# The order of the down projection's pairs, and the place where the fifth gate-up block is turned

**Profile.** How to read it: one execution, slowest core, us unless ns; L and a number is a source line. 1 busy time by engine, 2 the same in 40 slices (tenths; PEclk the granted TensorE clock), 3 DMA queues, 4 the chain that set the end, 5 groups by cost and what they waited for, 6 DMA issues and landing times.

```text
span 427.0 us, 5232 instructions; the slowest of 8 cores (422.7 to 427.0 us)
## 1 busy us (share of the span) xinstructions
PE 410.1 (96%) x1962; PEld 340.5 (80%) x1962; DVE 307.3 (72%) x336; ACT 242.3 (57%) x268; POOL 9.2 (2%) x24
## 2 busy tenths in 40 slices
PE   8899999999999999998999999999999999999793
PEld 7687888878888898886888888898888788897582
DVE  2793845546769947789798445384889999878893
ACT  3966310535568824784555135445779687777750
POOL 2000210000000001000000000000000000000000
PEclk9899999999999999999999999999999999999998
DMA  7784151356758517776475053587999999999911
GB/s 184 235 224 147 51 148 50 93 204 197 220 173 246 181 67 191 271 231 193 151 210 184 1 196 149 196 271 263 300 341 335 337 320 332 339 331 316 348 60 50
DMA packets 25000, 88.97 MB, mean 208 GB/s; under 512 B 2960, under 2 KB 3216, under 8 KB 24976
## 3 DMA queue, kind: packets, MB, share of 16 engines
q1 hardware_dynamic: 23904, 85.47, 62.4%
q0 software_dynamic: 928, 3.15, 2.7%
q10 hardware_dynamic: 144, 0.02, 0.0%
HBM read 88.10 MB, written 0.53 MB: 208 GB/s over the span
## 4 chain that ended last, share of the span: by engine, by line
PE 80%; DMA 7%; DVE 6%; ACT 3%; issue 3%; SPq 0%; ACTq 0%
PE proj L1382 12%; PE proj L1384 12%; PE proj L1386 12%; PE proj L1331 5%; PE proj L1333 5%; PE proj L1335 4%; DMA late_raw<-w_stream 4%; PE proj L1260 3%; PE proj L1261 3%; PE proj L1262 3%; PE ps_b L1424 3%; DMA raw<-x_t 2%; PE ps_a L1260 2%; PE ps_b L1262 2%; PE ps_b L1261 2%
## 5 line engine op out<-in xcount | busy, mean ns | idle before, releaser
L761 DVE TENSOR_TENSOR w_lo<-raw,w_hi 128x1024 fp32r<-128x1024 f32 (+1 forms) x78 | 93.6, 1215 | 55.3 <-ACT w_hi L505 55.3
L505 ACT CAST w_hi<-raw 128x1024 fp32r<-128x1024 f32 (+1 forms) x78 | 80.8, 1043 | 92.4 <-PE proj L1386 37.5
L761 DVE TENSOR_TENSOR late_split<-late_raw,late_split 128x1024 fp32r<-128x1024 f32 x33 | 39.9, 1220 | 0.0
L505 ACT CAST late_split<-late_raw 128x1024 fp32r<-128x1024 f32 x33 | 34.4, 1050 | 7.4 <-DMA late_raw<-w_stream 7.3
L1331 PE MATMUL proj<-h_hi,w_hi 128*128 128x512 f32 x112 | 35.9, 402 | 0.0
L1333 PE MATMUL proj<-h_lo,w_hi 128*128 128x512 f32 x112 | 35.0, 394 | 0.0
L1335 PE MATMUL proj<-h_hi,w_lo 128*128 128x512 f32 x112 | 34.6, 390 | 0.0
L1382 PE MATMUL proj<-w_hi,h_hi 128*128 128x512 f32 x96 | 30.2, 395 | 1.6 <-DVE w_lo L761 1.6
L761 DVE TENSOR_TENSOR late_split<-late_raw,w_hi 128x1024 fp32r<-128x1024 f32 x22 | 26.8, 1220 | 4.4 <-ACT w_hi L505 4.3
L1384 PE MATMUL proj<-w_lo,h_hi 128*128 128x512 f32 x96 | 29.7, 390 | 0.0
L1386 PE MATMUL proj<-w_hi,h_lo 128*128 128x512 f32 x96 | 29.6, 390 | 0.0
(11 more groups left out here) (255 smaller groups left out, 814.8 us busy)
## 6 DMA issues: line engine op xcount, KB each, us to landing
raw<-w_stream SPq DMA_DIRECT2D x97, 512.0 KB, 4.9
late_raw<-w_stream SPq DMA_DIRECT2D x55, 512.0 KB, 8.9
raw<-x_t SPq DMA_DIRECT2D x8, 512.0 KB, 5.0
raw<-w_stream SPq DMA_DIRECT2D x2, 384.0 KB, 9.9
spatial<-w_spatial POOLq DMA_DIRECT2D x1, 512.0 KB, 5.3
hgrn_g<-rows POOLq DMA_DIRECT2D x1, 512.0 KB, 5.9
mixed<-rows POOLq DMA_DIRECT2D x1, 512.0 KB, 6.6
ln_b<-rows POOLq DMA_DIRECT2D x1, 512.0 KB, 7.7
```

The costliest lines, as they stand in the source:

```text
L505: nc.scalar.copy(hi[:, cols], src[:, cols]).then_inc(w_hi_ready, 1)
L761: nc.vector.tensor_tensor(lo[:, rest], src[:, rest], f32(hi[:, rest]), ALU.subtract).then_inc(w_lo_ready, 1)
```

**Old kernel.**

| | us |
|---|---|
| time before, median of 3 runs | 434.82 |
| the three runs | 434.82, 477.39, 431.61 |
| time of the profiled execution | 428.68 |
| its span on the slowest core | 427.0 |
| TensorE busy with matmuls | 410.1 (96%) |
| VectorE busy | 307.3 (72%) |
| ScalarE busy | 242.3 (57%) |
| share of TensorE in the chain that ended last | 80% |

**Reference program.**

```python
# ... two gated branches, merged and projected, give x ...
h = rms_norm(x, norm_ffn_g[l])
gu = jnp.einsum('bsd,df->bsf', h, w_gate_up[l])          # 1024 -> 2 * 2816
gate, up = jnp.split(gu, [D_FF], axis=-1)
x = x + jnp.einsum('bsf,fd->bsd', jax.nn.silu(gate) * up, w_down[l])   # 2816 -> 1024
return rms_norm(x, norm_final_g)
```

**Modification.** The down projection's list of pairs is put in another order. Before, all eleven pairs of the first half came ahead of the eleven of the second. Now ten pairs of the first half come first, then four of the second, then the first half's last pair, then the other seven of the second. The addition to the residual for the first half follows its last pair, which is now the fifteenth step. In `act_steps` the fifth block, which was turned behind the last step of the sixth gate-up block and split at the second down step, is turned behind the second down step and split at the third. The sixth block keeps its places (steps 1, 7 and 8 of the down projection). The weights are laid out in the order of the steps, as before.

```diff
-    "down": [(half, pair) for half in range(2) for pair in range(FC // 2)],
+
+    "down": [(0, pair) for pair in range(FC // 2 - 1)] + [(1, pair) for pair in range(4)] + [(0, FC // 2 - 1)]
+    + [(1, pair) for pair in range(4, FC // 2)],
 }
+LEFT_DOWN = PAIRS["down"].index((0, FC // 2 - 1))
...
-    return [(after, 0), (after, 6), (after, 7)] if n > 7 else [(after, 0), (after, n - 1), ("down", 1)]
+    return [(after, 0), (after, 6), (after, 7)] if n > 7 else [(after, 0), ("down", 1), ("down", 2)]
...
             def add_ffn(b):
-                dve.wait_ge(tiles_done, done("down", FC // 2 * (b + 1) - 1))
+                dve.wait_ge(tiles_done, done("down", FC - 1 if b else LEFT_DOWN))
...
-                elif at == ("down", FC // 2):
+                elif at == ("down", LEFT_DOWN + 1):
                     add_ffn(0)
                     row_stats(0, x2_ready, 1)
```

**Effect.** The edit saved 0.50% of the run time.

| | before | after |
|---|---|---|
| median of 12 runs, us | 432.15 | 429.76 |
| ratio of after to before | | 0.9950, 95% interval 0.9931 to 0.9968 |
| profiled execution, us | 428.68 | 428.81 |
| its span, us | 427.0 | 427.1 |

The kernel is faster by half a per cent: 0.0050 x 432.15 is 2.2 us, with the interval from 1.4 to 3.0 us. (One run on each side that fell into a state with a lower granted clock is left out of the ratio.) The two profiled executions show the same span, so the gain has to be read in the stretch that was changed.

The account below looks back on a forecast made before the run. TensorE was taken to set the time to the end, so the change is worth the waits removed less those made: about 1.7 us below 433.2 us gives 431.5 us, range 427.5 to 435.5.

Parts of the forecast that it names:

- one wait of TensorE: Before the eleventh down pair, which needs the last gate-up block split: a 2.2 us wait that should vanish.
- 1.7 us and not 2.8: At the eleventh pair's gap: VectorE's next weight split ends near 404.7, so 1.7 us are won, not 2.8.
- some 0.5 us of wait: At the eighth down pair: weight splits slip about a microsecond behind the fifth block, so TensorE may wait this long.
- A wait that did not simply vanish: At the fifth block's turn: its 0.6 us wait, with the input long ready behind the second down pair.

**Why the prediction was right.**

The main cause of the gain is one wait of TensorE, and it went. In the kernel before, TensorE stood still for 2.24 us at the eleventh of the 22 down pairs, which reads the last gate-up block; after the change the eleventh pair runs without a wait, on all eight cores, and the only wait behind it on the slowest core is 0.25 us. With the new order of pairs alone, the fifth block's turn left where it was, the kernel took 0.9955 (0.9939 to 0.9971) of the time before, the same as the whole change with 0.9950 (0.9931 to 0.9968).

- Why the wait was there: the prediction said that ScalarE reaches the last block's copy only behind weight casts that wait for DMA. That held. With the old order kept and the last block merely split two steps earlier, the wait fell to 0.51 us, now for the pair's own weights, and the time to 0.9955 (0.9934 to 0.9977).
- Why 1.7 us and not 2.8 (the two waits of 2.2 and 0.6 us together): the prediction said that VectorE, which works in order, stands at the block's low part and splits no weights meanwhile, so that the thirteenth pair then waits for its weights. That held too. In the kernel before, the high part of the thirteenth tile was cast at 396.76 us, yet VectorE split it only at 403.29, behind the block for which it stood idle 2.06 us. After the change that split ended at 406.25 and the pair started at 406.35. From the start of the block's low part to the end of the last product the time went from 17.17 to 15.54 us, by 1.63 us, where 1.7 was forecast. (In another place the prediction says that the four pairs that fill the gap have their weights split already; that was so for the first two of them only, which is why the third waits.) The Trainium skill, in "PSUM — Partial Sum Buffer", section "Engine vs sequencer instructions", says that the queues of ScalarE, VectorE and GpSimd are strict FIFO; this trace agrees, with the 2.06 us of idle time ahead of a split whose input lay ready.
- The measured gain is 2.2 us, with an interval from 1.4 to 3.0. 1.63 us lies inside it, but so do the whole wait of 2.24 and the 2.8 that the prediction rejected, so the time of the kernel does not tell these apart; the 1.63 rests on the trace, where all eight cores after the change show 15.53 or 15.54 us from the low part to the last product. Whether the rest is scatter or a small share of the turn isn't settled: with the later turn alone the kernel took 0.9983 (0.9963 to 1.0003) of the time before, which doesn't exclude zero, and from the low part to the last product it took 17.16 us, as before.
- A term that was too large: some 0.5 us of wait was thought possible at the eighth pair, because the fifth block's copy moves behind a cast that waits for DMA. On the slowest core no such wait showed: the copy did move behind that cast, but the weight split that the eighth pair needs still ended at 398.74 us, ahead of the pair's first product at 399.02. On three other cores the eighth pair did wait for that split, 0.17 to 0.37 us. The term was not in the sum.
- A wait that did not simply vanish: TensorE had waited 0.55 us before the fifth block's turn for the block's gated product, and the prediction moved the turn to where this product is long ready. But the first down pair, which now stands in the turn's place, needs the same product by the code, since it frees the pair's accumulator; the prediction missed that. The product ended at 388.55 us, and the pair started at 388.76, 0.88 us behind the last gate-up product. Six of the eight cores waited there after the change, 0.88 to 1.29 us; before it, four waited at the turn, 0.42 to 0.82 us. With the turn alone moved the first pair waited on two cores only (0.30 and 0.76 us), so the size of this wait differs from one execution and core to the next.
- The forecast of 431.5 us started from 433.2 us, the middle of two runs; over 12 runs the kernel before stands at 432.15 and the kernel after at 429.76 us. The range, 427.5 to 435.5 us, would have held a kernel without any gain too; so it is the waits in the trace, and not the time, that speak for the mechanism.

**What to carry to other kernels.**

When an accumulation has two independent halves, the step with the late operand can be put behind steps of the other half; one such step brought most of the gain here (15.82 us from the making of the late operand to the last product, against 15.54 for four and 17.17 for none). Look first at why the operand is late: moving its copy two places up in the queue of the engine that makes it was worth as much as the new order. And price the gain by the next in-order queue that the late operand held up, not by the length of the wait: here a wait of 2.24 us gave 1.63 in the trace.

**What the runs showed of the hardware.**

Executions of nearly the same program, and the cores within one execution, differ by about 2 us in when they reach the same step behind the same weights. From the end of the last gate-up product to the start of the sixth block's low part, which stands behind the same weight casts in all of them, five profiled executions took 17.41 (before), 16.81 (after), 16.29 (new order alone), 15.52 (turn alone) and 17.34 us (one pair ahead) on their slowest cores. The eight cores of the kernel before took 15.15 to 17.41 us for it in one execution. That the arrival of the weights makes the difference is likely and not shown: nearly every weight cast in this stretch of the kernel before waited for DMA, 0.20 to 1.35 us each. The scatter is as large as the gain, so single spans (427.0 and 427.1 us) show nothing of it; a measure that starts behind the last DMA wait that held TensorE up, from that low part to the last product (17.17 and 17.16 without the new order, 15.54 and 15.53 with it), does.
